# Attention's constant rows set by chunk and by two engines, merge operands loaded and split before attention ends

## The diff under test

In attention, VectorE sets the constant rows of the first buffer pair alone, in four chunks of 512 columns, the first chunk ahead of the masks and the others behind them. The cumulative rows of a chunk are loaded once that chunk is cleared. GpSimd sets the rows of the second pair. For the merge, the tiles of the first chunk of branches 1 and 2 and of the weights are allocated before attention (buffer 0 of `q_a`, `q_b`, `k_a` and `k_b` now lies in the branch tiles). In attention's last head these operands are loaded; after the last exponent ScalarE makes the high parts of the branches and VectorE the low parts, and GpSimd splits the first weight tile. The merge then takes the branches in the order 1, 2, 0. The diff, cut to its core:

```diff
-def attend(nc, ident, scratch, spent=()):
+def attend(nc, ident, ones_col, w_branch, scratch, ahead, spent=()):
...
+        early = [ahead["y_hi"][0], ahead["y_hi"][1], ahead["y_lo"][0], ahead["y_lo"][1]]
+        q_a, q_b, k_a, k_b = ([e, sb(n, [P, S], F32R)] for n, e in zip(("q_a1", "q_b1", "k_a1", "k_b1"), early))
...
# gpsimd, after the masks
+            pool.memset(k_a[1][HD:KA, :].bitcast(F32), 0.0).then_inc(edges_set[1], 1)
+            pool.wait_ge(edges_set[1], 1)
+            pool.memset(q_a[1][HD:KA, :].bitcast(F32), 0.0).then_inc(edges_set[1], 1)
+            pool.wait_ge(edges_set[1], 2)
+            pool.memset(q_a[1][HD:HD + 2, :].bitcast(F32), 1.0).then_inc(edges_set[1], 1)
+            pool.wait_ge(edges_set[1], 3)
+            pool.memset(k_a[1][ROW_M:KA, :].bitcast(F32), -1.0).then_inc(edges_set[1], 1)
+            pool.wait_ge(edges_set[1], 4)
+            pool.memset(v_one[1][:, :, 2 * HD:2 * HD + 1].bitcast(F32), 1.0).then_inc(edges_set[1], 1)
+            pool.wait_ge(edges_set[1], 5)
# gpsimd, after the last step of attention
+            pool.wait_ge(ahead["w_loaded"][0], 16)
+            pool.tensor_tensor(ahead["w_hi"][0][:, :, :], ahead["raw"][0][:, :, :],
+                               ones_col[:, 0:1, None].broadcast_to([P, N_BR * BR_K, P]), ALU.mult).then_inc(ahead["w_split_hi"], 1)
+            pool.wait_ge(ahead["w_split_hi"], 1)
+            pool.tensor_tensor(ahead["w_lo"][0][:, :, :], ahead["raw"][0][:, :, :], ahead["w_hi"][0][:, :, :],
+                               ALU.subtract).then_inc(ahead["w_split"], 1)
# sync
-                    sp.wait_ge(edges_set[b], 4)
+                    sp.wait_ge(edges_set[b], 4 * c + 1 if h == 0 else 1)
...
+                if t == STEPS - PER_HEAD + 2:
+                    sp.wait_ge(scored, STEPS - PER_HEAD)
+                    for j in range(2):
+                        sp.dma_start(ahead["y_lo"][j][:, :].bitcast(F32).rearrange("p (k s) -> p k s", k=BR_K),
+                                     scratch["y"][ORDER[j]].rearrange("k p s -> p k s")[:, :, 0:CH]).then_inc(ahead["y_loaded"][j], 16)
+                    w_view = w_branch.rearrange("o b (k p) n -> p (o b k) n", p=P)
+                    for b in range(2):
+                        sp.dma_start(ahead["raw"][b][:, :, :], w_view[:, :, b * P:(b + 1) * P]).then_inc(ahead["w_loaded"][b], 16)
# tensor
+                    if h == 0:
+                        pe.wait_ge(edges_set[0], 4 * (i // TPC + 1))
...
+                if t == 0:
+                    pe.wait_ge(edges_set[0], 4 * NCH + 1)
...
-            pe.wait_ge(frames_set, 4)
-            pe.wait_ge(edges_set[0], 5)
+            pe.wait_ge(frames_set, 3)
# scalar
+                if t == STEPS:
+                    for j in range(2):
+                        act.wait_ge(ahead["y_loaded"][j], 16)
+                        nc.scalar.copy(ahead["y_hi"][j][:, :], ahead["y_lo"][j][:, :].bitcast(F32)).then_inc(ahead["y_high"], 1)
# vector
-            for b in range(2):
-                dve.memset(q_a[b][HD:KA, :].bitcast(F32), 0.0).then_inc(edges_set[b], 1)
-                dve.memset(k_a[b][HD:KA, :].bitcast(F32), 0.0).then_inc(edges_set[b], 1)
...
+            def edges(c):
+                cols = slice(c * CH, (c + 1) * CH)
+                dve.memset(k_a[0][HD:KA, cols].bitcast(F32), 0.0).then_inc(edges_set[0], 1)
+                dve.memset(q_a[0][HD:KA, cols].bitcast(F32), 0.0).then_inc(edges_set[0], 1)
+                dve.wait_ge(edges_set[0], 4 * c + 2)
+                dve.memset(q_a[0][HD:HD + 2, cols].bitcast(F32), 1.0).then_inc(edges_set[0], 1)
+                dve.memset(k_a[0][ROW_M:KA, cols].bitcast(F32), -1.0).then_inc(edges_set[0], 1)
+
+            edges(0)
+            dve.tensor_copy(ident_r[:, :], ident[:, :]).then_inc(frames_set, 1)
+            dve.wait_ge(consts, 4)
+            dve.tensor_copy(mask[:, :], mask_f[:, :]).then_inc(frames_set, 1)
+            dve.tensor_copy(wide[:, :], wide_f[:, :]).then_inc(frames_set, 1)
+            for c in range(1, NCH):
+                edges(c)
+            dve.memset(v_one[0][:, :, 2 * HD:2 * HD + 1].bitcast(F32), 1.0).then_inc(edges_set[0], 1)
+            dve.memset(least_r[:, :, :].bitcast(F32), 0.0).then_inc(frames_set, 1)
...
+                    if n == CHUNKS - 1 and t == last_step(n) + 7:
+                        for j in range(2):
+                            dve.wait_ge(ahead["y_high"], j + 1)
+                            dve.tensor_tensor(ahead["y_lo"][j][:, :], ahead["y_lo"][j][:, :].bitcast(F32), ahead["y_hi"][j][:, :],
+                                              ALU.subtract).then_inc(ahead["y_low"], 1)
                     if last_step(n) + 7 <= t < last_step(n) + 11:
                         invert(n, t - last_step(n) - 7)
...
+ORDER = (1, 2, 0)
+def merge_ahead(nc, ctx):
+    return {"y_hi": [sb(f"y_hi0_{b}", [P, BR_K * CH], F32R) for b in (1, 2)], "y_lo": [sb(f"y_lo0_{b}", [P, BR_K * CH], F32R) for b in (1, 2)],
+            "raw": [sb(f"w_raw{b}", [P, N_BR * BR_K, P]) for b in range(2)],
+            "w_hi": [sb(f"w_hi{b}", [P, N_BR * BR_K, P], F32R) for b in range(2)],
+            "w_lo": [sb(f"w_lo{b}", [P, N_BR * BR_K, P], F32R) for b in range(2)],
...
# merge, sync
-            load_w(0, 0, 0)
             load_y(0, 0)
-            load_y(0, 1)
-            load_w(0, 1, 1)
-            load_y(0, 2)
-            load_y(1, 0)
             load_step_gates(0, 0, 0, 0)
             load_y(1, 1)
+            load_step_gates(1, 1, 1, 0)
             load_y(1, 2)
-            load_step_gates(1, 1, 1, 0)
+            load_y(1, 0)
             load_step_gates(2, 0, 0, 1)
...
# merge, gpsimd
-            split(0, 0)
             split(1, 1)
# merge, tensor: branch b of each chunk is now ORDER[j], and waits and banks go by j
-                    for b in range(N_BR):
+                    for j, b in enumerate(ORDER):
...
# merge, vector: the loop over features 1 and 2 of the first half is unrolled
-            with dve.Fori(1, 3) as i:
+            for i in range(1, 3):
```

More of the change, by code:

```diff
@@ L1258, with sb, sem, merge @@
 N_BR = 3
-def merge(nc, ones_col, w_branch, scratch):
+ORDER = (1, 2, 0)
+def merge_ahead(nc, ctx):
+    def sb(name, shape, dt=F32):
+        return ctx.enter_context(nc.sbuf_tensor("me_" + name, shape, dt))
+    def sem(name):
+        return ctx.enter_context(nc.semaphore("me_" + name))
+    return {"y_hi": [sb(f"y_hi0_{b}", [P, BR_K * CH], F32R) for b in (1, 2)], "y_lo": [sb(f"y_lo0_{b}", [P, BR_K * CH], F32R) for b in (1, 2)],
+            "raw": [sb(f"w_raw{b}", [P, N_BR * BR_K, P]) for b in range(2)],
+            "w_hi": [sb(f"w_hi{b}", [P, N_BR * BR_K, P], F32R) for b in range(2)],
+            "w_lo": [sb(f"w_lo{b}", [P, N_BR * BR_K, P], F32R) for b in range(2)],
+            "w_loaded": [sem(f"w_loaded{b}") for b in range(2)], "y_loaded": [sem(f"y_early{b}") for b in (1, 2)],
+            "w_split_hi": sem("w_split_hi"), "w_split": sem("w_split"), "y_high": sem("y_high"), "y_low": sem("y_low")}
+def merge(nc, ones_col, w_branch, scratch, ahead):
     YT = N_BR * BR_K
@@ L1270, in sem, with y_tiles @@
             return ctx.enter_context(nc.semaphore("me_" + name))
[L1272 to L1276, removed]
+        def y_tiles(kind):
+            tiles = [[sb(f"{kind}{s}_{b}", [P, BR_K * CH], F32R) if s or not b else ahead[kind][b - 1] for b in range(N_BR)] for s in range(3)]
+            return [[t[:, :].rearrange("p (k s) -> p k s", k=BR_K) for t in of_slot] for of_slot in tiles]
+        y_hi, y_lo = y_tiles("y_hi"), y_tiles("y_lo")
+        raw, w_hi, w_lo = ahead["raw"], ahead["w_hi"], ahead["w_lo"]
         gate = [sb(f"gate{c}", [P, N_BR, CH]) for c in range(2)]
@@ L1280, in merge @@
         ps = [ctx.enter_context(nc.psum_tensor(f"me_ps{i}", [P, CH], F32)) for i in range(2 * N_BR)]
-        w_loaded = [sem(f"w_loaded{b}") for b in range(2)]
-        y_loaded = [[sem(f"y_loaded{c}{b}") for b in range(N_BR)] for c in range(NCH)]
+        w_loaded = ahead["w_loaded"]
+        y_loaded = [[sem(f"y_loaded{c}{b}") if c or not b else ahead["y_loaded"][b - 1] for b in range(N_BR)] for c in range(NCH)]
         g_loaded = [sem(f"g_loaded{c}") for c in range(2)]
         stored = [sem(f"stored{c}") for c in range(2)]
-        w_split_hi, w_split, y_high, y_low = sem("w_split_hi"), sem("w_split"), sem("y_high"), sem("y_low")
+        w_split_hi, w_split, y_high, y_low = ahead["w_split_hi"], ahead["w_split"], ahead["y_high"], ahead["y_low"]
         product, gated, added = sem("product"), sem("gated"), sem("added")
@@ L1298, in load_y @@
                 k = slice(b * BR_K, (b + 1) * BR_K)
-                sp.dma_start(y_lo[c % 3][:, k, :].bitcast(F32), y_view[:, k, c * CH:(c + 1) * CH]).then_inc(y_loaded[c][b], 16)
+                sp.dma_start(y_lo[c % 3][b].bitcast(F32), y_view[:, k, c * CH:(c + 1) * CH]).then_inc(y_loaded[c][b], 16)
             def load_w(half, f, b):
@@ L1323, in store @@
```

(61 more changed lines are left out.)

## The program it belongs to

```
def forgetting_attention(q, k, v, log_f):          # 8 heads of 64, 2048 positions
    c = jnp.cumsum(log_f, axis=-1)
    for blk in range(S // Q_BLOCK):
        s = einsum(qb, kb) * scale + c[q] - c[k]   # causal mask
        outs.append(softmax(s) @ vb)

def hybrid_mixer(h, ...):
    z = h @ w_in
    y_a = forgetting_attention(q, k, v, log_f)     # branch 0
    y_b = multiscale_pool(z[...], w_pool, s_pool)  # branch 1
    y_c = spatial_gating(gelu(z[...]), ...)        # branch 2
    merged = (gates[0] * (y_a @ w_branch[0]) + gates[1] * (y_b @ w_branch[1])
              + gates[2] * (y_c @ w_branch[2]))
    return merged @ w_out                          # then a mixture of experts follows
```

## The kernel as it stood

| | us |
|---|---|
| median of 3 runs | 2788.02 (2778.66 to 2788.38) |
| time of the profiled execution | 2783.09 |
| its span | 2781.2 |
| PE busy | 2565.4 (92%) |
| DVE, ACT, POOL busy | 1462.1, 1035.2, 972.2 |
| PE idle before the first matmul of attention | 16.33 |
| all waits of PE for DVE's `me_y_lo` in the merge | 28.3, the longest 25.1 |

### Profiler output for the unedited kernel

How to read it: one execution, slowest core, us unless ns; L and a number is a source line. 1 busy time by engine, 2 the same in 40 slices (tenths; PEclk the granted TensorE clock), 3 DMA queues, 4 the chain that set the end, 5 groups by cost and what they waited for, 6 DMA issues and landing times. The chain is left out here.

```text
span 2781.2 us, 37404 instructions
## 1 busy us (share of the span) xinstructions
PE 2565.4 (92%) x11978; PEld 2064.3 (74%) x11978; DVE 1462.1 (53%) x1828; ACT 1035.2 (37%) x1370; POOL 972.2 (35%) x562
## 2 busy tenths in 40 slices
PE   7999998999999999969999995999799939999995
PEld 5877776888888888847777774888688827777774
DVE  6367755343000000046777775776444388888894
ACT  6222221221111111117777773000121127888884
POOL 2211111111211112118777783434133133444443
PEclk9999999999999999969999997999899969999998
DMA  6233222111222222133333316776544349898883
GB/s 193 73 100 110 94 87 69 31 38 57 78 73 72 68 72 76 60 88 100 97 91 91 103 45 198 215 206 184 169 157 160 121 165 349 305 294 279 289 289 82
DMA packets 240176, 377.27 MB, mean 136 GB/s; under 512 B 23488, under 2 KB 140224, under 8 KB 231904
## 3 DMA queue, kind: packets, MB, share of 16 engines
q1 hardware_dynamic: 223168, 331.13, 36.7%
q0 software_dynamic: 13536, 41.96, 5.9%
q10 hardware_dynamic: 3392, 3.15, 0.5%
HBM read 315.15 MB, written 112.39 MB: 154 GB/s over the span
## 5 line engine op out<-in xcount | busy, mean ns | idle before, releaser
L358 PE MATMUL p_main<-hT_hi,p_w_hi 128*128 128x512 f32 x1504 | 607.2, 404 | 0.0
L358 PE MATMUL p_main<-hT_hi,p_w_lo 128*128 128x512 f32 x1504 | 586.8, 390 | 0.0
L358 PE MATMUL p_main<-hT_lo,p_w_hi 128*128 128x512 f32 x1504 | 586.2, 390 | 0.0
L98 POOL TENSOR_TENSOR p_w_hi<-p_w_raw,ones_col 128x1024 fp32r<-128x1024 f32 x49 | 94.5, 1929 | 917.4 <-PE p_main L358 857.3
L1003 POOL TENSOR_TENSOR at_p_lo<-at_probs,at_p_hi 128x1024 fp32r<-128x1024 f32 (+1 forms) x160 | 348.1, 2189 | 131.3 <-ACT at_p_hi L1176 131.1
L358 PEld LDWEIGHTS p_main<-hT_lo,p_w_hi 128*128 128x128 f32 x1504 | 282.8, 188 | 67.2 <-issue 10.5
L358 PEld LDWEIGHTS p_main<-hT_hi,p_w_hi 128*128 128x128 f32 x1504 | 282.9, 188 | 66.9 <-issue 10.7
L358 PEld LDWEIGHTS p_main<-hT_hi,p_w_lo 128*128 128x128 f32 x1504 | 282.6, 188 | 59.6
L888 DVE COPY p_gate_bias_now<-p_gate_bias 128x1 f32 (+1 forms) x24 | 3.6, 153 | 470.4 <-ACT p_arena L669 470.4
L1214 DVE TENSOR_REDUCE at_least<-at_a 128x1 f32<-128x512 f32 (+2 forms) x320 | 180.9, 604 | 114.0 <-PE at_a L1084 94.4
L2320 DVE TENSOR_TENSOR ex_in_lo<-ex_raw_in,ex_in_hi 128x1024 fp32r<-128x1024 f32 x184 | 216.7, 1220 | 35.5 <-ACT ex_in_hi L2249 35.0
(11 more groups left out here) (289 smaller groups left out, 4942.1 us busy)
## 6 DMA issues: line engine op xcount, KB each, us to landing
ex_raw_in<-in_w_dram SPq DMA_DIRECT2D x92, 1024.0 KB
ex_raw_out<-in_w_dram SPq DMA_DIRECT2D x46, 1024.0 KB
p_w_raw<-in_w_in_dram SPq DMA_DIRECT2D x49, 512.0 KB, 4.4
branch_gates<-p_arena SPq DMA_DIRECT2D x96, 256.0 KB, 2.2
me_gate<-branch_gates SPq DMA_DIRECT2D x32, 768.0 KB, 7.3
me_w_raw<-in_w_branch_dram SPq DMA_DIRECT2D x16, 768.0 KB, 9.7
me_y_lo<-branch_out SPq DMA_DIRECT2D x12, 1024.0 KB, 10.2
p_arena<-in_x_dram SPq DMA_DIRECT2D x16, 512.0 KB, 3.7
```

Of the source, the lines that this page charges most:

```text
L98: pool.tensor_tensor(hi[:, :, :], raw[:, :, :], ones_col[:, 0:1, None].broadcast_to([P, KD, P]), ALU.mult).then_inc(weights["split_hi"], 1)
L358: m = nc.tensor.matmul(main[c][:, :], w[b][:, k, :], h[:, k, cols], start=(n == 0), stop=(n == 3 * KD - 1))
```

## A guess before measuring

TensorE, busy for 92% of the span, was taken to stand idle at both ends of attention, where the change acts. Gains of 8 us (start) and 10.5 (merge) less 1.5 (stall) made 17 us: 2771 us, between 2760 and 2781.

## On the chip

Change in run time: -0.39%.

| | before | after |
|---|---|---|
| median | 2785.61 us (7 runs, 2778.66 to 2788.38) | 2775.29 us (7 runs, 2768.67 to 2783.03) |
| ratio | | 0.9961, 95% interval 0.9947 to 0.9974 |
| profiled execution, its span | 2783.09, 2781.2 us | 2775.29, 2773.5 us |

The change makes the kernel about 10.9 us faster (0.0039 of 2785.61; the interval is 7.2 to 14.8 us).

A forecast was written before the change was run, and what follows sets the result against it.

The forecast's parts named there:

- VectorE's shorter work at the start, 8 us: Attention's start: with the second pair's long memsets on GpSimd, VectorE reaches the first reduction near 1209.4 instead of 1217.34.
- The burst of early loads stalls VectorE in the last head, 1 to 2 us: Attention's last head: early loads, about 12 us of DMA, precede a row-sum load; VectorE may stall, the sweep behind it.
- The early low parts delay the merge's opening by 2 us: Attention's end: two low parts, 2.25 us each alone, precede the last inversions; a wait of 8.49 us hides the rest.
- The first product 11.4 us sooner by the merge's part, with a wait of 2 us for branch 0: Merge's start: first product near 1694 instead of 1705.36; two products take 7.5 us, branch 0 is ready near 1703.5.
- The 3 us of waits behind the merge's first product go too: Merge: TensorE's waits of 3 us that followed the first product in the kernel before disappear.
- Fewer bytes to load keep the later weights in step: 1 to 2 us lost at the third weight tile, net 10.5 us at the merge: Merge: 3.5 MB less to load keeps later gates and weights in step, leaving a net gain of 10.5 us.
- The strongest case against: Last head and merge: burst delays row sums, sweep and scores over 10 us, merge stays load-bound; about 2791 us, no chance given.

## Looking back

### Why the prediction held its range but promised more than came

The main cause of the measured gain of 10.9 us (7.2 to 14.8) is that TensorE's two idle stretches, at attention's start and at the merge's start, shrank: VectorE's first reduction in attention comes 5.1 us sooner, and from attention's last matmul to the merge's first it takes 13.8 us instead of 25.5. Both parts of the change contribute. Constant rows by chunk, put alone into the kernel before, brought the merge's opening and its last product 5.6 us forward (time 3.3 us less, 0.3 to 6.1). Loading and splitting merge operands early, alone, brought the first product 9.4 us and the last 3.6 us forward (time 1.7 us less, from 2.2 more to 5.6 less, so the times alone don't show this part). Together the last product comes 9.9 us sooner, which is the measured gain within its error. The prediction said 17 us, from 8 at attention's start, 10.5 at the merge and 1.5 against it. It was right that both idle stretches shrink and held its range, but all three terms came out worse than it said. The measured 0.4% lies in the band "within 0.5%", which it had given the smaller chance, 0.34 against 0.62 for more. Its 2771 us also started from 2788.02, the median of three runs; from 2785.61, the median of seven, 17 us would have made 2768.6, and 2775.29 was measured.

- **VectorE's shorter work at the start, 8 us.** Right in kind: the sweep resumes earlier and no later step takes it up. Mis-sized: 5.1 us at the first reduction. The sum left the three small casts hardly more than their old 0.2 to 0.3 us each, but they took 1.39 to 1.97 us and ended with GpSimd's memsets. With GpSimd's memsets held until the casts were done, the casts took 0.22 to 0.29 us and the first reduction came 2.86 us sooner, 7.95 us sooner than before, which is the predicted 8. The Trainium skill, page "SBUF — State Buffer", section "SBUF: two separate sides", says that a VectorE operation in a two-port mode, such as an fp32 copy within SBUF, and a GpSimd operation share a pair of ports as an exclusive lock for a whole instruction, and that the loser blocks. The trace agrees for the casts (ends at 1202.2 and 1204.2, memsets' ends at 1202.1 and 1204.0), and VectorE's memsets were not slowed (0.48 us beside GpSimd's and without them). The prediction counted ten memsets of VectorE before; there are eleven, and the one left out takes 0.07 or 0.38 us, which changes nothing.
- **The burst of early loads stalls VectorE in the last head, 1 to 2 us.** The mechanism was right, the size too small: 3.1 us. VectorE stood 3.11 us in front of reductions that the sweep needed, waiting for a load of row sums, and TensorE's granted clock was 0.83 in those 10 us. In the kernel whose third weight tile is loaded earlier, with the same code up to there, the loss was 2.0 us, so single traces differ by a microsecond. With the loads eight steps later, when no reduction was left behind the row sums that they delay, the loss was gone and the merge opened 3.3 us sooner. Most of the delay was in issuing: the load was issued 11.0 us after the store of the sums instead of 3.1, behind two weight loads that took 4.81 us to issue and a store that took 4.80, where that store took 0.51 before. From issue to landing it took 4.3 us, before 3.0. The Trainium skill, page "DMA: Bandwidth & Descriptors", section "Queues, rings and completion order", says that each DMA engine takes descriptors in the order of the ring. A later landing behind bulk loads at 283 GB/s would fit that, but no run here separates it from shared bandwidth.
- **The early low parts delay the merge's opening by 2 us.** Right: from attention's last matmul to the opening it took 13.6 us instead of 11.8.
- **The first product 11.4 us sooner by the merge's part, with a wait of 2 us for branch 0.** Right: from attention's last matmul to the first product it took 13.8 us instead of 25.5, 11.7 us less, and the wait was 1.79 us.
- **The 3 us of waits behind the merge's first product go too.** Only in part: the wait of 2.33 us went, and the one of 0.9 us in the merge's second half stayed.
- **Fewer bytes to load keep the later weights in step: 1 to 2 us lost at the third weight tile, net 10.5 us at the merge.** This step failed. TensorE waited 5.82 us (0.79 before), and the granted clock was 0.64 in the 4 us after it, against 1.00 in the 6 us that follow. From attention's last matmul to the merge's last product it took 287.8 us instead of 295.1: 7.3 us, not 10.5. Bytes weren't what held the tile, its place in the order of issue was. Its load stood behind the fourth gates, whose buffer comes free only when VectorE has gated the products that used it, so it was issued only 8.7 us sooner after attention's last matmul (40.95 us instead of 49.65), while the first product came 11.7 us sooner. With that one load moved ahead of the third gates the wait vanished and the stretch from opening to last product fell from 274.2 to 268.3 us.

The terms as they came out in the trace: 5.8 us from the start (the lead of the exponents), less 3.1 in the last head, which leaves 2.6 at attention's last matmul, plus 7.3 at the merge, 9.9 us in all. With the three shortfalls mended together (casts ahead of GpSimd's memsets, early loads eight steps later, third weight tile ahead of the third gates) the kernel was 19.2 us faster than before (13 to 25) and the last product came 21.4 us sooner.

The strongest case against, a burst that holds the sweep up by over 10 us with nothing gained at the merge, did not come: the burst cost 3.1 us in the changed kernel and 1.9 to 3.8 us in the others that kept it.

### What to carry to other kernels

When operands are fetched ahead of a stage, follow the stage on to its next load: the earlier start was worth here only what the slowest later operand allowed, so bring that load forward too. Put a burst of loads where no small round trip that an in-order engine waits for lies behind it; eight steps later the same bytes cost nothing there. Work moved to GpSimd wasn't free for VectorE here: its three short casts lost 2.86 us beside GpSimd's memsets, and letting them go first gave that back.

### What the runs showed of the hardware that was not expected

- VectorE casts of 128x128 took 0.21 to 0.23 us alone and up to 1.47 us beside a GpSimd memset; VectorE memsets of 33x512 took 0.48 us either way.
- With 3.5 MB of loads on SyncE's queue, two weight loads took 4.81 us to issue and the store behind them 4.80 us, where that store took 0.51 in the kernel before.
- VectorE memsets of 512 columns show 0.48 us and start 0.54 us apart, those of 2048 show 1.76 us and start 2.14 us apart; where the next one waits for the one before it is 0.65 and 2.25 us. By their starts, four quarters cost 0 to 0.4 us more than one whole.
- A wait can cost more than its length: after 5.82 us idle the granted clock was 0.64 in the next 4 us, and until 1737 matmuls started 0.43 us apart instead of 0.23. After 1.79 us idle it was 1.00.
- In stages whose code no kernel here changes, the span behind the merge's last product varied by 10 us between the eight profiles (803.5 to 813.6).
